# Gathered V rows: TensorE adds all of them, VectorE none

## What was changed

`FIRST_DVE_HEAD` is 0, so the condition holds for every item: `shares` gives each quarter zero rows for VectorE, and `adder` answers "pe" for every row. The schedule, the gathers, the buffers and the making of the diagonals are as before.

```diff
+FIRST_DVE_HEAD = 0
 DVE_ROWS = [(), (2,), (1, 2), (0, 1, 2)]
 PE_ROW = 1.75
 DVE_ROW = 0.43
@@
     for j in range(ITEM_COUNT):
         for q in range(4):
-            if ITEMS[j][1] == SAMPLE:
+            if ITEMS[j][1] == SAMPLE or ITEMS[j][2] >= FIRST_DVE_HEAD:
 
                 out[j, q] = 0
                 continue
```

## What the kernel has to compute

```python
def peer_tokens(xb, w_q, sub_keys, u_tab, v_tab):
    q = (xb @ w_q).reshape(t, PEER_HEADS, 2, PEER_DKEY_HALF)
    s = jnp.einsum('thpd,hpnd->thpn', q, sub_keys)
    ...                                  # top 16 of each half, top 16 of their sums: sc, idx
    g = jax.nn.softmax(sc, axis=-1)
    u_sel = jnp.take(u_tab, idx, axis=0)                      # rows of 1024 float32
    hid = jnp.einsum('td,thkd->thk', xb, u_sel)
    a = g * jax.nn.gelu(hid, approximate=False)
    return jnp.einsum('thk,thkd->td', a, jnp.take(v_tab, idx, axis=0))

h = h + mix
h = h + peer(rmsnorm(h, g_ffn), w_peer_q, sub_keys, u_tab, v_tab)
h = h + (p_l @ w_ple) * sigmoid(rmsnorm(h, g_ple) @ w_ple_gate + b_ple_gate)
```

## The kernel as it stood

| | before |
|---|---|
| measured, median of 3 | 3455.93 us |
| profiled execution | 3461.24 us, span 3459.5 us |
| PE busy | 2677.1 us (77%) |
| DVE busy | 2761.8 us (80%) |
| POOL busy | 2296.2 us (66%) |
| ACT busy | 798.0 us (23%) |
| DMA moved, mean rate | 1277.03 MB, 369 GB/s |
| mean granted TensorE clock | 0.886 |
| chain that ended last | PE 29%, DVE 26%, DMA 17%, POOL 14%, issue 10%, ACT 3% |

### Its profile

The page is one execution under the profiler, slowest core; times in us unless marked ns, Lnnn a source line. Parts: engine busy times, 40 slices in busy tenths (PEclk is TensorE's granted clock), DMA queues, the critical chain, the costliest instruction groups (busy, mean ns, idle before and its releaser), DMA issues.

```text
span 3459.5 us, 27482 instructions
## 1 busy us (share of the span) xinstructions
PE 2677.1 (77%) x7344; PEld 1234.5 (36%) x7344; DVE 2761.8 (80%) x6506; ACT 798.0 (23%) x1426; POOL 2296.2 (66%) x2198
## 2 busy tenths in 40 slices
PE   7567859998778877877878789988878877656667
PEld 4423424553333323443522234453433323222222
DVE  1488896787899998688998986988899988777661
ACT  4104122662111103142110141653101112200012
POOL 0166666666667767677777677777767767777771
PEclk9788889999889988998999889999888998887788
DMA  6699999988999999999999999999999999999993
GB/s 230 228 357 412 383 357 366 344 321 322 330 327 409 402 410 407 413 394 395 409 409 406 386 408 375 411 366 353 402 365 390 404 408 389 412 400 371 389 403 102
DMA packets 330977, 1277.03 MB, mean 369 GB/s; under 512 B 38148, under 2 KB 39172, under 8 KB 323528
## 3 DMA queue, kind: packets, MB, share of 16 engines
q0 software_dynamic: 313344, 1140.99, 85.4%
q1 hardware_dynamic: 17480, 134.28, 9.7%
HBM read 1267.45 MB, written 6.82 MB: 368 GB/s over the span
## 4 chain that ended last, share of the span: by engine, by line
PE 29%; DVE 26%; DMA 17%; POOL 14%; issue 10%; ACT 3%; DVEq 0%; ACTq 0%; SPq 0%; POOLq 0%
DMA urows<-in_peer_u,idx 12%; DVE urows L1248 9%; PE experts L1527 9%; PE bank L1500 8%; POOL urows L861 7%; POOL vrows L861 7%; DMA vrows<-in_peer_v,idx 4%; PE bank L1510 3%; PE att_out L1500 3%; DVE h L1285 3%; DVE diag L1274 2%; DVE work L1144 1%; DVE work L1204 1%; DVE work L1200 1%; DVE part L1210 1%
## 5 line engine op out<-in xcount | busy, mean ns | idle before, releaser
L1527 PE MATMUL experts<-vrows,diag 128*128 128x512 f32 (+1 forms) x2876 | 1510.6, 669 | 598.5 <-DVE diag L1274 293.8
L1248 DVE CUSTOM_DVE_ANT_0 urows<-urows,query 128x1024 f32<-128x1024 f32 x1088 | 1313.4, 1212 | 278.0 <-DMA urows<-in_peer_u,idx 244.3
L861 POOL DMA_INDIRECT urows<-in_peer_u,idx x1024 | 1089.6, 1064 | 605.9 <-DVE hid L1248 245.3
L861 POOL DMA_INDIRECT vrows<-in_peer_v,idx x1024 | 1076.4, 1051 | 425.0 <-issue 276.4
L1527 PEld LDWEIGHTS experts<-vrows,diag 128*128 128x128 f32 (+1 forms) x2876 | 552.6, 204 | 1437.8 <-issue 1070.4
L1285 DVE SCALAR_TENSOR_TENSOR h<-vrows,amount,h 128x1024 f32<-128x1024 f32 x369 | 473.1, 1282 | 0.0
L1500 PE MATMUL bank<-weights,xT 128*128 128x512 f32 (+1 forms) x928 | 427.2, 613 | 11.1 <-issue 5.2
L1500 PEld LDWEIGHTS bank<-weights,xT 128*128 128x128 f32 (+1 forms) x928 | 162.9, 179 | 252.2 <-issue 243.8
L912 ACT ACTIVATE work<-bank 128x256 f32<-128x256 f32 (+2 forms) x74 | 31.1, 421 | 682.9 <-PE bank L1714 527.1
L1274 DVE TENSOR_TENSOR diag<-ident,amount 128x512 f32<-128x512 f32 x256 | 175.9, 687 | 2.2
L1500 PE MATMUL att_out<-weights,xT 128*128 128x512 f32 (+1 forms) x352 | 162.4, 611 | 0.0
(11 more groups left out here) (189 smaller groups left out, 2461.0 us busy)
## 6 DMA issues: line engine op xcount, KB each, us to landing
weights<-in_w_in SPq DMA_DIRECT2D x25, 2048.0 KB, 10.7
weights<-in_w_out SPq DMA_DIRECT2D x10, 2048.0 KB, 10.4
weights<-in_w_peer_q SPq DMA_DIRECT2D x10, 2048.0 KB, 10.8
urows<-in_peer_u,idx POOLq DMA_INDIRECT x1024, 8.6
vrows<-in_peer_v,idx POOLq DMA_INDIRECT x1024, 8.5
weights<-in_w_ple_gate SPq DMA_DIRECT2D x8, 2048.0 KB, 10.6
weights<-in_w_ple SPq DMA_DIRECT2D x4, 1024.0 KB, 8.0
weights<-in_sub_keysT SPq DMA_DIRECT2D x5, 512.0 KB, 6.8
```

Source lines behind the costliest of these rows:

```text
L861: pool.indirect_dma_start(out=rows[:, where, :], out_offset=None, in_=table, in_offset=bass.IndirectOffsetOnAxis(ap=index, axis=0))\
L1248: dve.tensor_tensor_reduce(row, row, query[:, :], 1.0, 0.0, ALU.mult, ALU.add, hid[:, j % 2, k:k + 1]).then_inc(dotted.sem, 1)
L1527: last = pe.matmul(experts[c][0:ROWS[t], :], diag[:, (4 * j + q) % ND, k % QUARTER, 0:ROWS[t]], vrows[:, n % NV, 512 * c:512 * c + 512], s ...
```

## Measured

The edit cost 8.3% of the run time.

The kernel takes 3742.79 us (median of 8 runs, 3731.13 to 3750.27) where the kernel before takes 3454.69 us: 1.0834 times as long, 95% interval 1.0817 to 1.0851, or 288 us more. One of the eight runs of the kernel before took 9953 us and doesn't count in the ratio. The forecast was 3640 us, with a range of 3560 to 3720. The direction was right; the loss is over half as large again as forecast.

A forecast was written before the change was run, and what follows sets the result against it. The prediction took DMA to bound the routing stretches and TensorE to be fullest beside mixers. Stretch excesses of 152 us, plus 50 for a TensorE never quite full, less 15 for VectorE's relief, gave 3640 us, range 3560 to 3720.

The forecast's parts named there:

- what bounds the kernel: Whole kernel: DMA engines busy throughout beside routing; TensorE fullest beside a mixer, 267 of 300, 194 of 210, 256 of 300 us.
- the price of a row: TensorE's row additions: four instructions and 2.1 us a row, estimated 1.75 us at full clock; 369 rows make 645 us.
- the sum over each mixer stretch: Clock-shrunk busy time plus 1.75 us a row: 41 us over (600 to 900), 20 (1290 to 1750), 58 and 33 (1990 to 2500).
- Unused time: Mixer stretches: TensorE never reaches 100%; at 96% these stretches cost some 50 us more.
- Relief of VectorE: Gathers: gives back little, perhaps 15 us, since the DMA share beside it is 0.98 to 1.02 already.
- The first 128 dots: Outside the summed stretches: TensorE was said to have room elsewhere, so no loss was counted.
- The rival that would have made it faster: VectorE's additions and their V buffers paced the gathers, TensorE's waits only slack: near 3430 us; faster given 3%.
- The clock: Mixer stretches: a TensorE without pauses should hold a higher clock, so old busy time shrinks, as 267 to 248 us.

## Review

### Why the prediction had the direction right and the size wrong

Words used here: TensorE's work at full clock is its busy time weighted by the clock granted in it. Dots are VectorE's 1088 dot products, one a gather step, numbered from 0; they mark the same place of the program in every trace. The program has three mixer stretches, where a mixer runs beside the gathers: dots 128 to 224, 368 to 512 and 592 to 768, which are 539 to 899, 1301 to 1737 and 1952 to 2499 us of the kernel before. Between them lie the routing stretches.

**Main cause.** The change makes the kernel 288 us slower (3742.79 us, 1.0834 times) because it puts 639 us of TensorE work, 369 rows of 1.73 us, largely where TensorE had no room. The proof is a run that keeps the change's order, waits and buffers and shrinks only the moved rows' matmuls, to 0.16 us a row (most of their sums is left out): it takes 3455.98 us, the time before (ratio 1.0001, 0.9991 to 1.0011). With 80 us of added work (that run) the kernel loses nothing, with 169 us (16 columns a matmul) 42 us, with 330 us (half the columns) 88 us, with 639 us 288. The first 80 us of work go into TensorE's idle time or are paid by VectorE's relief, and of the last 309 us two thirds go into the span. In between the curve isn't smooth (42 us for 89 of work, then 46 for 161); why, no run shows.

**It is local.** Moving only the 172 rows that meet the two fullest mixer stretches cost 218 us; moving only the other 197 cost 65. Together 283 of the 288.

**Step that held: what bounds the kernel.** The prediction said that TensorE is the fullest engine where a mixer runs beside the gathers, that VectorE has its rows just there, and that the routing stretches wouldn't change. They didn't, within 3 us each, and 282 of the 284 us between the two traces lie in the mixer stretches. That VectorE's rows lie where TensorE is full is what the kernel's own share rule works for: it gives VectorE rows where the estimate for TensorE is high.

**Step that held: the price of a row.** Estimated 1.75 us at full clock (no working was given; it is also the constant `PE_ROW` of the kernel's share rule), measured 1.73 (639 us over 369) and 1.72 in the timeline. The Trainium skill (FP8 and Floating Point Precision, TensorE Precision Notes) has four passes through the array for float32; a row's 1024 columns in four passes, at one column a cycle of the 2.4 GHz level, would be 1.71 us, an estimate from the four passes of that page with one column a cycle assumed, and the trace agrees with its 1.72 us.

**Step that failed: the sum over each mixer stretch.** The prediction added the moved rows to each whole stretch and counted what went over its length. It put 41, 20 and 91 us in the three stretches, 152 together, plus 50 for a TensorE that is never quite full, less 15 for VectorE: 187. Measured: 96, 46 and 140 us there, with the few us elsewhere 284. The gap of 97 us has four parts (the routing stretches give 4 us of it back).

1. *Work too small, 32 us.* With the stretches cut at the right places and the full-clock work that the trace gives, the excess of work over the old span is 74 + 20 + 90 = 184 us, not 152 (after: 433.5, 455.8 and 637.2 us of work against old spans of 359.5, 435.4 and 547.4). All of the 32 us is in the first stretch, 74 against 41. It was begun at 600 us, where it begins at 539: TensorE was busy 59.3 of the 61 us between, and VectorE had 9 rows there, which makes 14 us. The old busy time was shrunk by the mean clock of the stretch, which counts idle time too, and the engine's clock while it is busy is higher: from 600 to 900 us the mean clock is 0.93, which made 248 us of 267, but the work weighted by the clock of each matmul is 252, 4 us more. The other 14 us are work beyond the 62 rows that VectorE held in the stretch: TensorE had 122 us more of it, as of 70 rows. Over all the windows of the sum the mean clock hid 27 us (1005.4 against 978), but behind the first stretch other errors made up for it.

2. *Unused time too small, 48 us.* After the change the three stretches have 1624.7 us for 1526.5 us of work; 98 us are still idle or at the lower clock, where 50 were allowed. The work doesn't spread over the stretch: it goes in good part into short blocks that were full already. Here are dots 128 to 160, and then 640 to 672, of the kernel before, of the one after, and of the run with 0.16 us a row (window and length in us, then busy us of PE, PEld, DVE, ACT and POOL with instruction counts, the mean granted clock, the DMA share and GB/s):

```profile
539.20:663.70 124.50, 121.70 (x376) 56.66 (x375) 78.64 (x113) 51.66 (x71) 74.37 (x70) 1.00 0.95 361
...
2094.50:2204.50 110.00, 107.58 (x321) 49.67 (x321) 77.98 (x110) 39.19 (x54) 77.35 (x73) 1.00 1.01 404
```

```profile
548.00:717.90 169.90, 167.59 (x490) 78.59 (x489) 51.62 (x89) 49.36 (x68) 65.17 (x70) 1.00 0.76 266
...
2273.50:2439.20 165.70, 161.91 (x444) 73.83 (x442) 49.38 (x86) 37.58 (x51) 69.37 (x73) 0.98 0.81 284
```

```profile
529.80:662.10 132.30, 129.99 (x435) 61.44 (x434) 51.49 (x91) 49.38 (x68) 63.51 (x68) 1.00 0.91 340
2103.30:2227.30 124.00, 119.57 (x392) 56.84 (x391) 49.71 (x86) 37.73 (x52) 67.15 (x71) 0.97 0.97 373
```

   In both blocks TensorE was busy 98% of the time at full clock before the change, with 2.8 and 2.4 us idle. VectorE held 23 and 24 rows there. What came in lengthened the block: +45.4 and +55.7 us, 101 of the 284 us in 64 of 1088 dots, for 45.9 and 51.3 us more work. Even with 0.16 us a row they are 8 and 14 us longer. About half of the 8 and 9 us of added work in them is the small matmuls themselves; TensorE also did more instructions of the neighbouring blocks in them (435 and 392 in all, 376 and 321 before). The same sum of work and idle time, made over blocks of 32 dots instead of whole stretches, with 3% of each block left unused and the same 1.73 us a row, gives 214 us. The result hangs on the size of the block, and that was picked with the time known: over 64 dots it is 177 us, over 16 dots 251, over 8 dots 294, beside the measured 284. That short blocks count is shown by the two above; which size is right isn't. The prediction averaged the full blocks with half-empty ones beside them. That it is the fixed order and the 7 V buffers that keep TensorE from doing the work of a full block in a neighbour with room is argued: no run gave it more buffers or another order.

3. *Relief of VectorE too large, 12 us.* It was put at 15 us, and the trace of the change shows 3, in the last stretch (dots 912 on), no more than the scatter: with only the 172 rows of the two fullest stretches moved, this stretch is 4 us shorter with nothing changed in it. The relief exists there when TensorE doesn't take the work: in the run with 0.16 us a row the last stretch is 558.1 us against 571.5. In the change TensorE's busy time there goes from 383.3 to 470.7 us.

4. *The first 128 dots, 9 us,* were taken to have room enough. These 9 us may be scatter: in the run of the 172 rows the same dots, with nothing changed in them, were 9 us shorter.

**The rival that would have made it faster** was that VectorE's additions and their V buffers paced the gathers, with 3430 us. It fell: with VectorE's additions gone and 80 us of TensorE work in their place, where the change puts 639, the kernel takes the time before, 3455.98 us. That VectorE was 26% of the chain that ended last didn't mean that less VectorE work would shorten it. GpSimd's waits read the same way. In dots 128 to 160 GpSimd waited 12.6 us for TensorE's row additions before, and 84.0 us after (listed: who waits, for whom, us in total, times, longest; first before, then after):

```profile
POOL vrows L861 <- PE experts L1527: 12.6, 4, 8.2
...
POOL vrows L862 <- PE experts L1528: 84.0, 28, 8.2
```

It looks like a shortage of buffers, and it is the way in which a full TensorE slows the gathers; the wait by itself isn't the cost: with the same order and 0.16 us a row GpSimd still waits 376 us in all for TensorE's row additions (149 before), and the kernel takes the time before.

**The clock** gave some back. The mean granted clock rose from 0.886 to 0.942, and what TensorE lost to it while busy fell by 104 us. The Trainium skill (TensorE: Matmul & The Clock Gate, Part 1) says that the clock has two levels and that activity keeps it at the upper one. The trace agrees: 1.00 in dots 128 to 160, where TensorE was 98% busy, and 0.72 in dots 0 to 32, where it was busy 39 of 85 us. But in the two fullest blocks, dots 128 to 160 and 640 to 672, the clock stood at 1.00 before the change, so there it had nothing left to give.

### What to carry to other kernels

When work moves onto an engine, sum it in short blocks and not over a whole stage: here two blocks of 32 steps that were 98% busy grew by 45 and 56 us for 46 and 51 us more work, and the idle time beside them didn't help. How short a block has to be isn't settled here; try several sizes and take the spread as part of the range. Weight busy time by the clock of each instruction, not of the stretch. And a busy share of 80% with a large part of the last chain doesn't make an engine the limit: with 431 us less work on VectorE and 80 us more on TensorE the kernel took the same time, and only the last stretch, where TensorE wasn't full, was some 13 us shorter.

### What the runs showed of the hardware

A float32 matmul row with 1/32 of the columns (16 instead of 512) didn't cost 1/32 of the time: 0.36 us against 1.72 us for its four instructions, 0.09 us each. With 32 instead of 128 weight columns and one matmul instead of two, two instructions took 0.16 us. In the sum over a whole trace the two came to 0.46 and 0.22 us of full-clock work a row. With the first the kernel took 42 us more than before, with the second nothing more. What part of it is the weight load and what the matmul itself wasn't measured apart.
